# Attention scores issued two steps ahead with three score buffers, and both low-rank gate projections from one weight tile

**Trace summary.** How to read it: one execution, slowest core, us unless ns; L and a number is a source line. 1 busy time by engine, 2 the same in 40 slices (tenths; PEclk the granted TensorE clock), 3 DMA queues, 4 the chain that set the end, 5 groups by cost and what they waited for, 6 DMA issues and landing times.

```text
span 2957.4 us, 36649 instructions
## 1 busy us (share of the span) xinstructions
PE 2574.8 (87%) x11470; PEld 1945.1 (66%) x11470; DVE 2321.2 (78%) x2630; ACT 1776.5 (60%) x2209; POOL 288.3 (10%) x382
## 2 busy tenths in 40 slices
PE   3999777565991699999999999999999999999986
PEld 2367544344451577878787787878887788877762
DVE  6533466544334699999999999999999999999975
ACT  2123321333211578888887888878887788877771
POOL 2000000000004100000000010011000000000006
PEclk8999755777995899999999999999999999999998
DMA  7515000100217596929078547831099265999968
GB/s 290 199 57 209 33 1 13 46 1 1 109 70 201 209 392 250 367 77 348 28 269 341 213 144 282 310 116 35 35 346 395 93 223 214 371 395 395 395 256 303
DMA packets 232990, 593.80 MB, mean 201 GB/s; under 512 B 14752, under 2 KB 16076, under 8 KB 229740
## 3 DMA queue, kind: packets, MB, share of 16 engines
q1 hardware_dynamic: 210672, 521.83, 47.7%
q0 software_dynamic: 22272, 71.36, 6.5%
HBM read 536.46 MB, written 56.69 MB: 201 GB/s over the span
## 4 chain that ended last, share of the span: by engine, by line
PE 33%; DVE 25%; issue 15%; DMA 12%; ACT 11%; POOL 3%; ACTq 1%; SPq 0%; DVEq 0%; POOLq 0%
DMA R<-in_b_gate_up_dram 10%; PE PS L895 10%; DVE Q L1579 10%; ACT Q L1171 6%; PE PS L694 5%; PE PS L864 4%; DVE more_ring L1579 4%; PE PS L619 3%; DVE R L1601 3%; PE PS L674 2%; PE PS L802 2%; ACT more_ring L1171 2%; ACT R L1191 1%; DVE Q L1596 1%; POOL slot_token L559 1%
## 5 line engine op out<-in xcount | busy, mean ns | idle before, releaser
L895 PE MATMUL PS<-Q 128*128 128x512 f32 x4992 | 1211.8, 395 | 8.1 <-DVE Q L1579 4.8
L895 PEld LDWEIGHTS PS<-Q 128*128 128x128 f32 x4992 | 932.8, 189 | 202.5 <-DVE Q L1579 7.5
L1579 DVE TENSOR_TENSOR Q<-W,Q 128x1024 fp32r<-128x1024 f32 x832 | 976.9, 1219 | 69.5 <-ACT Q L1171 69.5
L1171 ACT ACTIVATE Q<-W 128x1024 fp32r<-128x1024 f32 x832 | 828.4, 1050 | 109.8 <-DMA R<-in_b_gate_up_dram 52.9
L895 PE MATMUL PS<-more_ring,Q 128*128 128x512 f32 x2496 | 607.2, 392 | 2.6 <-DVE Q L1596 2.6
L895 PEld LDWEIGHTS PS<-more_ring,Q 128*128 128x128 f32 x2496 | 466.0, 188 | 115.8 <-issue 17.1
L1579 DVE TENSOR_TENSOR more_ring<-W,more_ring 128x1024 fp32r<-128x1024 f32 x416 | 498.1, 1218 | 0.6 <-ACT more_ring L1171 0.5
L1171 ACT ACTIVATE more_ring<-W 128x1024 fp32r<-128x1024 f32 x416 | 426.9, 1053 | 35.0 <-PE PS L895 33.9
L619 PE MATMUL PS<-ident,R 128*128 128x128 f32 x960 | 147.1, 291 | 113.0 <-DMA R<-h_rows,IX 50.4
L619 PEld LDWEIGHTS PS<-ident,R 128*128 128x128 f32 x960 | 119.1, 149 | 152.3 <-issue 77.2
L619 PE MATMUL PS<-ident,W 128*128 128x128 f32 (+1 forms) x288 | 73.3, 383 | 144.6 <-DVE W L1478 86.2
(11 more groups left out here) (205 smaller groups left out, 2119.1 us busy)
## 6 DMA issues: line engine op xcount, KB each, us to landing
W<-in_w_gate_up_dram SPq DMA_DIRECT2D x256, 1024.0 KB, 12.1
W<-in_w_down_dram SPq DMA_DIRECT2D x64, 2048.0 KB, 9.4
R<-in_b_gate_up_dram SPq DMA_DIRECT2D x64, 512.0 KB, 14.3
expert_rows<-R POOLq DMA_DIRECT2D x52, 512.0 KB, 6.6
W<-in_w_ada_dram SPq DMA_DIRECT2D x24, 1024.0 KB, 7.5
expert_rows<-W SPq DMA_DIRECT2D x4, 4096.0 KB, 30.5
W<-in_w_in_dram SPq DMA_DIRECT2D x4, 2048.0 KB, 9.0
W<-in_x_dram SPq DMA_DIRECT2D x3, 2048.0 KB, 12.9
```

The source lines that it names most:

```text
L895: m = pe.matmul(PS[:, 2 * h + a, :], rows[:, k, :], piece[place(s)][:, a * 512:(a + 1) * 512], start=(k == 0 and step == 0), stop=(k == KD ...
L1171: a.activation(hi[place(s)], raw[:, s % NS, :], ACT.Copy).then_inc(hi_done, 1 + skip)
L1579: v.tensor_tensor(lo[place(s)], raw[:, s % NS, :], hi[place(s)].bitcast(F32), ALU.subtract).then_inc(lo_done, 1 + skip)
```

**Old kernel.**

- time, median of 3: 2957.02 us (2955.45 to 2961.58)
- profiled execution: 2959.03 us, span 2957.4 us
- PE busy: 2574.8 us (87%)
- PE weight loads (PEld) busy: 1945.1 us (66%)
- DVE busy: 2321.2 us (78%)
- ACT busy: 1776.5 us (60%)
- POOL busy: 288.3 us (10%)
- mean granted TensorE clock: 0.916

**Task.**

```python
proj = h @ w_in                                   # h: 1024 x 1024
gq, gk, gv, gg, glr, aq, ak, av = jnp.split(proj, split_at, axis=-1)   # glr: 2 * 16 columns
lr_f, lr_b = jnp.split(glr, 2, axis=-1)
la_f = jax.nn.log_sigmoid(lr_f @ w_gk_fwd + b_gk_fwd) / 16.0
la_b = jax.nn.log_sigmoid(lr_b @ w_gk_bwd + b_gk_bwd) / 16.0
...
def window_attention(q, k, v, sink):              # 8 query heads, 2 key heads, head width 64
    # blocks of 128 queries; each sees its own block of keys and the two beside it
    s = jnp.einsum('bnikgd,bnjkd->bnkgij', qb, kb) * (HD ** -0.5)
    s = jnp.where(valid, s, NEG_INF)              # |kpos - qpos| <= 128
    p = jax.nn.softmax(jnp.concatenate([s, sink_logit], axis=-1), axis=-1)[..., :-1]
    return jnp.einsum('bnkgij,bnjkd->bnikgd', p, vb)
```

**Change tried.**

- In window attention, TensorE does the scores of steps 0 and 1 first and then, for each w, the scores of step w+2 ahead of the products of step w; the query transposes of a block move one step earlier, to even w. VectorE does `normalised(w)` and then `masked_max(w + 2)`. The score buffer and the small tile `am` have three places instead of two; the third score buffer lies where the low-rank rows were.
- The two low-rank projections become one: a weight tile of 48 columns holds the forward rank in columns 0 to 15, zeros in 16 to 31 and the backward rank in 32 to 47. There are 2 groups of 8 matmuls instead of 4, and 2 copies out of PSUM instead of 4. The gate matmuls read partitions 0 to 15 or 32 to 47. The weights come in two loads, and GpSimd zeroes the gap first, which the loads wait for.
- Counters that other engines wait on shrink by 2.

```diff
--- before.py
+++ after.py
@@ -79,7 +79,7 @@
         ada_ring = W[:, 8192:16384].rearrange("p (r n) -> p r n", r=4)
         AQ = W[:, 8192:12288].rearrange("p (t n) -> p t n", t=NT)
         AKV = W[:, 12288:14336].rearrange("p (t n) -> p t n", t=NT)
-        LR = W[0:RANK, 14336:16384].rearrange("p (b s) -> p b s", b=2)
+        LR = W[0:48, 14336:15360]
         win_ring = W[:, 16384:24576].rearrange("p (r k n) -> p r k n", r=2, k=KD)
         GI = W[:, 16384:24576].rearrange("p (a s) -> p a s", a=8)
         wout_sb = W[:, 16384:24576].rearrange("p (k n) -> p k n", k=KD)
@@ -95,7 +95,7 @@
         kT = R[:, 0:1024]
         qT = R[:, 1024:2048].rearrange("p (b n) -> p b n", b=2)
 
-        SC = W[:, 4096:7168].rearrange("p (b j n) -> p b j n", b=2, j=4)
+        SCB = [W[:, o:o + 1536].rearrange("p (j n) -> p j n", j=4) for o in (4096, 5632, 14336)]
 
         xn2 = R[:, 8192:10240].rearrange("p (b d) -> p b d", b=2)
         h2T = R[:, 10240:11264].rearrange("p (k s) -> p k s", k=KD)
@@ -147,8 +147,8 @@
         cT = sb("cT", [P, 2, KD])
         bgk = sb("bgk", [4, P])
         bgT = sb("bgT", [P, 4])
-        wgk = sb("wgk", [RANK, 2, 256])
-        wlr = sb("wlr", [P, KD, 2 * RANK])
+        wgk = sb("wgk", [48, 256])
+        wlr = sb("wlr", [P, KD, 48])
         wrt = sb("wrt", [P, KD, NE])
         ggla = sb("ggla", [P, DV])
         sinkb = sb("sinkb", [P, QH])
@@ -162,7 +162,7 @@
         KS = W[:, 5120:5376].rearrange("p (b n) -> p b n", b=2)
         ST = W[:, 5376:5888].rearrange("p (b h n) -> p b h n", b=2, h=2)
         S = W[:, 5888:6144].rearrange("p (h n) -> p h n", h=2)
-        am = sb("am", [P, 2, 6, 4])
+        am = sb("am", [P, 3, 6, 4])
         LG = W[:, 3584:3840].rearrange("p (t e) -> p t e", t=NT)
         M8 = sb("M8", [P, NT, 8])
         I8 = sb("I8", [P, NT, 8], U32)
@@ -202,6 +202,7 @@
         small_in = sem("small_in")
         bada_in = sem("bada_in")
         acc_zero = sem("acc_zero")
+        wlr_zero = sem("wlr_zero")
         const_done = sem("const_done")
         ada_in = [sem(f"ada_in{r}") for r in range(4)]
         ada_used = sem("ada_used")
@@ -319,10 +320,10 @@
         f_out = sem("f_out")
         out_st = [sem(f"out_st{b}") for b in range(4)]
 
-        N_SMALL = 12
+        N_SMALL = 13
         HEAD_ORDER = (0, 2, 1, 3)
         N_FILL = 16 * (MAXB - NE) // NT
-        GJ = 12 + NT
+        GJ = 10 + NT
         groups = [("qk", C_Q, 512, 0), ("v", C_V, 512, 1), ("g", C_G, 512, 0), ("aq", C_AQ, 512, 1), ("akv", C_AK, 256, 0)]
 
         def nth(s):
@@ -349,8 +350,8 @@
             load(cvec[:, :], c.rearrange("a (k p) -> (a k) p", p=P))
             load(bgk[0:2, :], b_gk_fwd.rearrange("a (k p) -> (a k) p", p=P))
             load(bgk[2:4, :], b_gk_bwd.rearrange("a (k p) -> (a k) p", p=P))
-            load(wgk[:, 0, :], w_gk_fwd[0])
-            load(wgk[:, 1, :], w_gk_bwd[0])
+            load(wgk[0:RANK, :], w_gk_fwd[0])
+            load(wgk[32:32 + RANK, :], w_gk_bwd[0])
             load(wrt[:, :, :], w_router[0].rearrange("(k p) e -> p k e", p=P))
             load(rot[:, :, :, :].rearrange("p a t f -> p (a t f)"), rot_dram)
@@ -358,7 +359,9 @@
             load(ggla[:, :], g_gla_out.broadcast_to([P, DV]))
             load(sinkb[:, :], attn_sink.broadcast_to([P, QH]))
             load(brt[:, :], b_router.broadcast_to([P, NE]))
-            load(wlr[:, :, :], w_in[0, :, C_LR:C_LR + 2 * RANK].rearrange("(k p) n -> p k n", p=P))
+            sp.wait_ge(wlr_zero, 1)
+            load(wlr[:, :, 0:RANK], w_in[0, :, C_LR:C_LR + RANK].rearrange("(k p) n -> p k n", p=P))
+            load(wlr[:, :, 32:32 + RANK], w_in[0, :, C_LR + RANK:C_LR + 2 * RANK].rearrange("(k p) n -> p k n", p=P))
             assert small == N_SMALL, small
 
             sp.wait_ge(acc_zero, 1)
@@ -376,7 +379,7 @@
                 _, c0, n, slot = groups[g]
                 if g >= 2:
 
-                    sp.wait_ge(pj_ps, (8, 20, 28)[g - 2])
+                    sp.wait_ge(pj_ps, (8, 18, 26)[g - 2])
                 sp.dma_start(win_ring[:, slot, :, 0:n], w_in[0, :, c0:c0 + n].rearrange("(k p) n -> p k n", p=P)).then_inc(win_in[slot], 16)
 
             for j in range(KD):
@@ -502,6 +505,8 @@
                 link(pl.tensor_scalar(dst, dst, 1.0 / dim, EPS, ALU.mult, ALU.add))
                 pl.tensor_tensor(dst, dst, mhalf[:, 0:dst.shape[1]], ALU.pow).then_inc(ready, 1)
 
+            link(pl.memset(wlr[:, :, RANK:32], 0.0))
+            pl.nop().then_inc(wlr_zero, 1)
             for n_ in range(3):
                 link(pl.memset(acc[n_], 0.0))
             link(pl.memset(mhalf[:, :], -0.5))
@@ -539,7 +544,7 @@
                 rstd(st[:, t:t + 1], D, h_rstd)
             pl.wait_ge(fill_st, N_FILL)
 
-            pl.wait_ge(pj_ev, 12 + 3 * NT)
+            pl.wait_ge(pj_ev, 10 + 3 * NT)
             link(pl.memset(scanm, 1.0))
             link(pl.memset(scanm[:, 0:SEQ:CHUNK], 0.0))
             pl.nop().then_inc(scan_ready, 1)
@@ -674,13 +679,12 @@
                                 m = pe.matmul(PS[:, b, :], win_ring[:, slot, k, a * P:(a + 1) * P], hT[:, k, s * 512:(s + 1) * 512],
                                               start=(k == 0), stop=(k == KD - 1))
                             m.then_inc(pj_ps, 1)
-                    for d in range(2):
-                        for s in range(2):
-                            b = bank()
-                            for k in range(KD):
-                                m = pe.matmul(PS[0:RANK, b, :], wlr[:, k, d * RANK:(d + 1) * RANK], hT[:, k, s * 512:(s + 1) * 512],
-                                              start=(k == 0), stop=(k == KD - 1))
-                            m.then_inc(pj_ps, 1)
+                    for s in range(2):
+                        b = bank()
+                        for k in range(KD):
+                            m = pe.matmul(PS[0:48, b, :], wlr[:, k, :], hT[:, k, s * 512:(s + 1) * 512],
+                                          start=(k == 0), stop=(k == KD - 1))
+                        m.then_inc(pj_ps, 1)
                 else:
                     for t in range(NT):
                         q = NT * (g - 1) + t
@@ -701,7 +705,7 @@
                 p, d = divmod(u, 2)
                 if u or s:
                     pe.wait_ge(z_rd, 2 * u + s)
-                pe.matmul(PS[:, 7, :], wgk[:, d, p * P:(p + 1) * P], LR[:, d, s * 512:(s + 1) * 512],
+                pe.matmul(PS[:, 7, :], wgk[32 * d:32 * d + RANK, p * P:(p + 1) * P], LR[32 * d:32 * d + RANK, s * 512:(s + 1) * 512],
                           start=True, stop=True).then_inc(z_ps, 1)
 
             gate_logits(0, 0)
@@ -770,8 +774,8 @@
 
 
             def queries(t):
-                if t:
-                    pe.wait_ge(at_pr, 8 * t - 5)
+                if t > 1:
+                    pe.wait_ge(at_pr, 8 * t - 9)
 
                 for cc in range(4):
                     m = tr(PS[:, 4, cc * P:(cc + 1) * P], AQ[:, t, cc * P:(cc + 1) * P])
@@ -810,7 +814,7 @@
                     if q >= 2:
                         pe.wait_ge(at_pr, q - 1)
                     for b in range(hi - lo):
-                        m = tr(PS[:, 4 + q % 2, b * P:(b + 1) * P], SC[:, w % 2, j, b * P:(b + 1) * P])
+                        m = tr(PS[:, 4 + q % 2, b * P:(b + 1) * P], SCB[w % 3][:, j, b * P:(b + 1) * P])
                     m.then_inc(at_p, 1)
                     if n:
                         with_v(n - 1)
@@ -818,11 +822,12 @@
 
             queries(0)
             scores(0)
+            scores(1)
             for w in range(2 * NT):
-                if w + 1 < 2 * NT:
-                    if w % 2:
-                        queries((w + 1) // 2)
-                    scores(w + 1)
+                if w + 2 < 2 * NT:
+                    if w % 2 == 0:
+                        queries(w // 2 + 1)
+                    scores(w + 2)
                 products(w)
 
             for t in range(NT):
@@ -991,12 +996,12 @@
                 if k == 0:
                     a.wait_ge(win_in[slot], 16 * (g // 2 + 1))
                     if g > 1:
-                        a.wait_ge(pj_ps, 12 + NT * (g - 1))
+                        a.wait_ge(pj_ps, 10 + NT * (g - 1))
                 a.activation(WH[:, k, 0:nn], win_ring[:, slot, k, 0:nn], ACT.Copy).then_inc(wh_done, 1)
 
             def rows_high(q):
                 if q >= 2:
-                    a.wait_ge(pj_ps, 12 + q - 1)
+                    a.wait_ge(pj_ps, 10 + q - 1)
                 a.activation(HH[:, q % 2, :, :], hT[:, :, (q % NT) * P:(q % NT + 1) * P], ACT.Copy).then_inc(hh_done, 1)
 
             j = 0
@@ -1015,11 +1020,10 @@
                         weights_high(1, k)
 
                     a.wait_ge(ada_used, 3 * KD)
-                    for d in range(2):
-                        for s in range(2):
-                            a.wait_ge(pj_ps, j + 1)
-                            a.activation(LR[:, d, s * 512:(s + 1) * 512], PS[0:RANK, j % 6, :], ACT.Copy).then_inc(pj_ev, 1)
```

(34 more changed lines are left out.)

**Predicted.** The prediction took a serial ring between engines, not one engine, to bound the kernel where the change acts. It summed 80 + 13.8 - 1, about 93 us less, to 2864 us, range 2848 to 2885.

**Outcome.** New time over old: 0.9623, so faster.

The changed kernel takes 2845.37 us (median of 4, 2844.38 to 2848.41) against 2956.3 us of the kernel before beside it: the ratio is 0.9623, 95% interval 0.9606 to 0.964. That is 111 us less.

What follows compares the result with a forecast made beforehand.

Steps and rivals of the forecast that it cites:

- The ring: Wide attention steps: products plus the next step's normalising remain, 9.4 us against 15.93 us; the output projection starts 76 us earlier.
- The clock: Window attention: the granted clock, 0.78, should rise when TensorE idles less, estimated at another 4 us.
- The low-rank projection: Low-rank projection, 27.57 us of the chain: 32 matmuls instead of 64 remove half, 13.8 us.
- 1 us given back at the start: Start of the kernel: loads in smaller pieces and the wait on the zeroed gap cost 1 us.
- Everything behind moves along: Stages behind the attention move along, since their loads wait on the same steps; no separate size given.
- The feared slow way: Normalising waits for ScalarE's exponentials, ring keeps 15.5 us, only 13 us won, expert stage 19 us longer: 2963 us; chance 0.015.

**Why the prediction was right in its mechanism and too small in one term.**

**The main cause.** The window attention became 99.7 us shorter (239.5 to 139.8 us from the first scores to the output projection), because the mask and the maximum no longer stand in series with the normalising ahead of the products. With the attention part of the change alone the kernel took 2857.35 us against 2958.53 us. The gain has two layers. One is the shorter ring at an unchanged clock. The other is TensorE's granted clock, which the shorter idle keeps at its upper level for most of the attention (0.92 in the mean, 0.77 before). The kernel before with its idle time filled by useless transposes, and nothing else altered, became 22 us faster, and its attention 22.7 us shorter. That leaves 99.7 - 22.7 = 77 us to the ring, a difference of two runs' attention stages and not a measurement of its own. It is rough by some microseconds: the same old attention took 239.5 us in one trace and 236.8 us in another, and the changed kernel's attention ended with 9 us at a granted clock of 0.50, while the filled one had 0.98 over the whole stage.

**The ring: right.** The prediction reasoned that what is left of a step is the products and the normalising of the next step, with VectorE's other work hidden beneath, and counted 76 us for it. The trace of the changed kernel has that chain (last small exponential, normalising, transposes), and the rough 77 us above agree. The prediction put all of VectorE's work in a step at about 8 us and said that it fits beneath. It did, but with nothing to spare. In the steps of 7.59 us, those without query transposes, VectorE works from one normalising to the next without a wait; its last instruction ends at 558.73 us and the last small exponential at 558.66 us, and the trace does not tell which of the two holds the next normalising. Only in the steps of 8.52 us does VectorE wait, 0.51 us for the scores and 0.28 us for the exponential.

**The clock: the term that was mis-sized.** The prediction took the products at 7.2 us, as they stand in one step of the trace of before, where their first part ran at a granted clock of 0.50, and allowed 4 us in all for a better clock. Over the twelve wide steps the products took 6.9 to 7.9 us before, 7.5 us in the mean, and 5.5 to 5.7 us in the changed kernel: 1.8 us in each is 22 us. The filled kernel measured 22 us too. So the term lacked about 18 us, and the forecast gain of 93 us lay 18 us below the 111 us measured. (In the profiled executions the attention gained 99.7 us where 80 were forecast, 19.7 us more; the 3.6 us and 1.6 us told below are two smaller differences that partly cancel. The two profiled spans differ by 114.6 us, the medians by 111 us.) The sign was in the timeline of before and could have been used. Equal groups of one step take less time late in it than early: three transposes (L619) 0.90 us and then 0.55 us, and two steps later six matmuls with the values (L802) 1.54 us and then 0.87 us.

```profile
624.57 0.90 PE L619 MATMUL PS<-ident,W 128*128 128x128 f32 x3
...
626.33 0.55 PE L619 MATMUL PS<-ident,W 128*128 128x128 f32 x3
...
628.82 0.66 PE L619 MATMUL PS<-ident,W 128*128 128x128 f32 x4
...
654.14 1.54 PE L802 MATMUL PS<-W 128*64 128x128 f32 x6
...
656.44 0.87 PE L802 MATMUL PS<-W 128*64 128x128 f32 x6
```

Repricing the slow groups of the 7.2 us by such rows takes about 1.8 us off them, an estimate; 1.5 us were measured for that step. The ring of a step would then have come out shorter than the 8 us put down for VectorE, and VectorE would have been the next thing to ask about.

The section "HAM oscillation — how this bites in real kernels" of the page "TensorE: Matmul & The Clock Gate" of the Trainium skill describes a kernel whose bursts of matmuls are shorter than the DMA waits between them, so that each burst starts throttled again. This case's trace agrees in that each burst starts at half clock, though the wait here is for VectorE and is shorter than the burst: the granted clock is 1.00 at 616 us, 0.50 at 622 us after an idle of 5.82 us, and 1.00 again at 626 us, and in all twelve wide steps the first six transposes take 1.54 us.

**The low-rank projection: right.** 32 matmuls fewer were counted as 13.8 us, and the projection went from 27.57 to 13.86 us. With this part alone the kernel was 14 us faster (ratio 0.9956, interval 0.994 to 0.9973).

**1 us given back at the start: not told apart from the spread.** TensorE's first projection starts at 69.71 us instead of 69.00 us, and VectorE's first modulation step at 14.69 instead of 13.83 us. With the low-rank part alone the projection starts at 69.39 us. But in the five other kernels that keep the old low-rank loads it starts anywhere from 67.4 to 68.9 us, a spread wider than the difference, so it is not shown that the smaller loads or the wait on the zeroed gap cost the 0.7 us.

**Everything behind moves along: right to about 2 us.** From the output projection to the end the changed kernel takes 2198.7 us and the one before 2197.1 us. Not forecast was another gain ahead of the attention: from the start of the value projection to the first scores it is 354.9 instead of 358.6 us. The same amount of work runs there, and the stretches at half clock are shorter. After the idle at the head of the gate group the granted clock was 0.50 for six microseconds and more (210 to 216 us) before, and for three (197 to 200 us) in the changed kernel. It came in both kernels that have the merged low-rank projection and was absent with the attention part alone, but the projection is not what brings it: the kernel before with its idle time filled has the same instructions as before up to the attention, and its three groups took 44.7, 44.1 and 23.3 us, as in the changed kernel (44.5, 43.9, 23.3), and not 46.0, 44.7 and 24.5 us, as before. So these 3.6 us are no gain of the change that any run shows; what decides them stays open.

**The feared slow way did not occur.** It held that normalising, which waits for exponentials among the products, would keep the ring at 15.5 us. The steps measured 7.59 and 8.52 us. A wait of that kind does appear when only VectorE's order is changed and the scores stay one step ahead: a step is then 12.1 us, with ScalarE waiting 2.84 us for the next maximum, and the kernel is 48 us faster. With three buffers and the old VectorE order there is no gain beyond the uncertainty (ratio 0.9993, interval 0.9982 to 1.0005). So the change works as a pair: the order takes the mask off the path to the products, and the depth takes it off the path to the exponentials.

**What to carry to other kernels.**

When a ring of several engines is shortened, price the link on TensorE from rows at the full granted clock if the wait ahead of it goes away, and not from its present duration, whose first part may be at half. Look at one step microsecond by microsecond: groups of the same instruction and the same count, here three transposes in 0.90 us early in a burst and in 0.55 us later, give the price of the wait beyond the wait itself. Then add up the work of every other engine against the new, shorter step: here VectorE filled its 7.6 us. More buffers gained nothing here while VectorE did its work in the old order, so ask of each engine which of its two waiting tasks the others need first.

**What the runs showed of the hardware.**

- Work that nothing reads made the kernel 22 us faster (ratio 0.9927, interval 0.991 to 0.9943) by filling idle stretches of 5.8 us in a stage of 240 us. With 2.6 us of idle left before the products of the wide steps, some began at full and some at half clock; with 0.87 us left, all began at full clock. The filler was transposes alone.
- The time at half clock after an idle of the same length was not the same from group to group: more than six microseconds (210 to 216 us) in the kernel before and three (197 to 200 us) in the changed one, behind the same group of the same matmuls and idle stretches of 2.0 and 1.1 us. In the filled kernel, whose instructions up to there are those of the kernel before, it was three to four (207 to 211 us). A stage moved by 3.6 us with it.
- At full clock, groups of three, four and six of the products' transposes took 0.55, 0.66 and 0.87 us, and 44 of the filler 5.02 us: about 0.11 us for each further one in both, and a part of about 0.2 us that does not grow with the count. So the time of a short group, divided by its count, is not the price of one.
